# The further units of the large mixtures, moved from behind the last unit to behind the tenth

## The chip, the cores and the metric

The kernel runs on one core of a Trainium2 chip. The metric is the device time of one execution in microseconds (us). PE is the matrix engine (PEld its weight loads), DVE, ACT and POOL the vector, scalar and general engines; SP only issues DMAs here.

## The reference

Two transformer blocks over 512 tokens of width 1024. The first has one mixture of 16 experts, the second two layers with a mixture of 64 experts each. The large mixture, cut to what matters:

```python
def hier_moe(h, w_rg, b_rg, w_re, b_re, w_gate, w_up, w_down, ws_gate, ws_up, ws_down, w_sg):
    """Top-1 group, then top-2 experts inside the group; plus gated shared expert."""
    gl = (xt @ w_rg + b_rg).astype(jnp.float32)
    g_sel = jnp.argmax(gl, axis=-1)
    el = (xt @ w_re + b_re).astype(jnp.float32).reshape(N, N_GROUPS, EXPERTS_PER_GROUP_2)
    top_v, top_i = lax.top_k(el_sel, TOP_K)
    gate = jax.nn.softmax(top_v, axis=-1) * p_sel[:, None]
    ...
    def expert_block(args):
        xb, e = args
        hid = jax.nn.silu(xb @ w_gate[e]) * (xb @ w_up[e])
        return hid @ w_down[e]
    ...
    y = jnp.zeros((N, D), xt.dtype).at[tok_sorted].add(out[dest] * gate_sorted[:, None])
    ys = (jax.nn.silu(xt @ ws_gate) * (xt @ ws_up)) @ ws_down
    y = y + jax.nn.sigmoid(xt @ w_sg) * ys
```

Each expert has three weights of 1 MB in float32 (gate and up 1024 x 256, down 256 x 1024). 512 tokens with two experts each are 1024 places, 16 an expert on average.

## The kernel before

The program is written by hand, engine by engine. Every engine has a line of instructions of its own (`P`, `V`, `A`, `G`, `S` for PE, DVE, ACT, POOL and SP), and each completed step raises that engine's semaphore by one. `at(...)` looks up the value that a labelled step reaches, and `wait_ge` waits for it. Nothing is scheduled by a tool: the order in the functions below is the order on the engine.

The three mixtures are `MO[0]` (16 experts, "first mixture"), `MO[1]` and `MO[2]` (64 experts, "second" and "third"). In the large ones a unit is four experts of up to 32 tokens each (`G_` = 4, `C` = 32), so that 16 regular units, numbers 0 to 15, cover the experts. Tokens that don't fit go to further units, numbers 16 to 23, each again four places for (expert, 32 tokens). How many of those places are filled is known only on the chip: `count_of` loads the number from SBUF into a register, and `overflow` nests the further units in conditions, unit 16 under `count > 0`, unit 17 inside it under `count > 4`, and so on.

```python
        with line.e.If(cond):
            body()
        with line.e.Else():
            line.skip(n0)
```

The Else raises the engine's semaphore by as many steps as the body has, so that later waits hold on both ways (`skip`, line 58; for a DMA's semaphore it first waits for what is in flight, line 75).

A unit's steps are: `gather_gp` fetches its tokens' rows (`XG`, three buffers); `turn` transposes them on PE, and DVE and ACT evict them with scale and bias (`XGT`, two buffers); `gate_up` multiplies with gate and up (64 matmuls each), ACT makes silu, DVE the product; `hidden` transposes that; `down` multiplies with the down weights (32 matmuls), ACT and DVE split the result in two parts; `where_ve` builds the one-hot matrix of the tokens' places; `combine` adds the unit to all 512 tokens with 16 matmuls, and DVE adds the eight banks to `XN` (four tiles of tokens, two halves each). Round n of the loop on PE does gate and up of unit n, then hidden, down and combine of unit n - 1, with the turn of unit n + 1 between down and combine. Some rounds have steps of the shared expert between (`SIDE`).

The weights come through a ring of eight places of 1 MB (`Turn`, `load`). A load waits until the product that used the place's last content is done. In round n SP issues down of unit n - 1, then gate and up of unit n + 1, four loads each, so that two groups of four are in the ring at a time.

Behind round 15 the last unit's hidden, down and combine follow, then `overflow`. What comes next (the norm of the mixture's result over four tiles, `tiles_ve`, `tiles_ac`) waits for the combine of unit 23, which in the usual case is reached by the skips.

## Time and profile before

| | us |
|---|---|
| median of 3 runs | 2783.58 |
| lowest and highest | 2779.4, 2784.33 |
| the profiled execution | 2785.36 |
| its span, first to last instruction | 2783.3 |
| PE busy | 2252.7 (81%) |
| DVE busy | 1304.7 (47%) |
| ACT busy | 839.6 (30%) |
| moved by DMA | 668.45 MB, mean 240 GB/s |

The second mixture's rounds lie between about 1190 and 1673 us of the span, the third's between about 2220 and 2765. The granted TensorE clock is 0.914 on average. A line L220 or L239 is that of a helper (`mm`, `tt`), so groups are told apart by their tiles and shapes: `PS<-ring,arena` with 128x256 are gate and up products, with 128x512 and 32 matmuls down products, `PS<-second` with 128x512 combine products. The rows that matter are in a section below.

### The profile page before, as it was taken

How to read it: one execution, taken by the hardware profiler on the slowest of the kernel's cores; microseconds unless marked ns; L12 is line 12 of the kernel's file. 1: busy time of each engine (PE TensorE's matmuls, PEld its weight loads, DVE VectorE, ACT ScalarE, POOL GpSimd, SP SyncE). 2: the span in 40 equal slices, each digit the busy share in tenths (PEclk: the TensorE clock that was granted, in tenths of full speed). 3: DMA queues.
4: the chain of work that ended last, by engine and by line, in shares of the span. 5: the costliest groups of instructions: out<-in, count | busy, mean ns of one | idle time of the engine just before them, and what ended most of it. 6: DMA issues, size and time to landing. Idle time of an engine off the chain costs nothing. (4 is left out here: it accounts for less than half of the span.)

```text
span 2783.3 us, 43214 instructions
## 1 busy us (share of the span) xinstructions
PE 2252.7 (81%) x18058; PEld 1598.8 (57%) x18058; DVE 1304.7 (47%) x2048; ACT 839.6 (30%) x1372; POOL 193.6 (7%) x205
## 2 busy tenths in 40 slices
PE   4999998886996799886768666899988888768764
PEld 3977776885774589543334335677766744334332
DVE  3268787544222544542334336576545643233334
ACT  4167777221222523311111114444322411111112
POOL 2000100101001000100000000111101100000000
PEclk8999999997998799998889987999999999889887
DMA  7257776436885323799999972211112699999992
GB/s 286 84 189 230 230 230 220 47 119 243 311 324 188 121 91 122 290 385 393 415 408 414 404 286 85 61 47 40 47 47 106 223 377 416 405 412 414 408 396 93
DMA packets 210860, 668.45 MB, mean 240 GB/s; under 512 B 23693, under 2 KB 122710, under 8 KB 153814
## 3 DMA queue, kind: packets, MB, share of 16 engines
q1 hardware_dynamic: 195574, 625.04, 60.2%
q0 software_dynamic: 9648, 20.51, 2.2%
q10 hardware_dynamic: 5424, 19.93, 1.8%
q8 instruction: 149, 2.44, 0.4%
q14 instruction: 65, 0.53, 0.1%
HBM read 655.95 MB, written 23.62 MB: 244 GB/s over the span
## 5 line engine op out<-in xcount | busy, mean ns | idle before, releaser
L220 PE MATMUL PS<-second 128*128 128x256 f32 (+1 forms) x4944 | 940.9, 348 | 91.1 <-DVE second L250 53.9
L220 PE MATMUL PS<-ring,arena 128*32 128x256 f32 (+4 forms) x7424 | 756.7, 463 | 257.7 <-DMA ring<-in_moe_w_down 130.3
L220 PEld LDWEIGHTS PS<-second 128*128 128x128 f32 x4944 | 767.9, 194 | 243.4 <-DVE second L250 65.1
L220 PEld LDWEIGHTS PS<-ring,arena 128*32 128x32 f32 (+3 forms) x7424 | 403.2, 130 | 563.2 <-issue 394.6
L232 ACT ACTIVATE arena<-PS 128x512 f32<-128x512 f32 (+1 forms) x305 | 150.6, 494 | 698.4 <-PE PS L220 549.2
L220 PE MATMUL PS<-arena 128*64 128x64 f32 (+8 forms) x1728 | 301.7, 357 | 33.1 <-DVE arena L239 11.1
L220 PEld LDWEIGHTS PS<-arena 128*128 128x128 f32 (+4 forms) x1728 | 171.1, 167 | 144.0 <-issue 92.0
L239 DVE TENSOR_TENSOR second<-ring,second 128x1024 fp32r<-128x1024 f32 (+1 forms) x88 | 142.6, 1621 | 190.9 <-ACT second L232 185.9
L232 ACT ACTIVATE second<-PS,arena 128x512 fp32r<-128x512 f32 x66 | 45.4, 688 | 612.7 <-PE PS L220 611.6
L239 DVE TENSOR_TENSOR arena<-arena,PS 128x256 f32<-128x256 f32 (+1 forms) x83 | 43.5, 524 | 397.2 <-PE PS L220 396.0
L239 DVE TENSOR_TENSOR arena<-PS,arena 128x512 f32<-128x512 f32 x281 | 193.9, 690 | 71.4 <-PE PS L220 45.2
L232 ACT ACTIVATE arena<-arena 128x512 f32<-128x512 f32 (+5 forms) x239 | 169.0, 707 | 154.1 <-DVE arena L239 61.0
L228 PE MATMUL PS<-ident,arena 128*128 128x128 f32 x919 | 140.2, 299 | 88.0 <-ACT arena L232 53.4
L250 DVE SCALAR_TENSOR_TENSOR second<-PS,arena,second 128x512 fp32r<-128x512 f32 x66 | 49.6, 751 | 318.1 <-ACT second L232 314.7
L228 PEld LDWEIGHTS PS<-ident,arena 128*128 128x128 f32 x919 | 114.8, 154 | 143.9 <-issue 47.5
L239 DVE TENSOR_TENSOR arena<-arena 128x512 f32<-128x512 f32 (+9 forms) x290 | 177.4, 612 | 34.2 <-ACT arena L232 16.7
L232 ACT ACTIVATE second<-ring 128x1024 fp32r<-128x1024 f32 (+1 forms) x88 | 120.5, 1370 | 214.1 <-PE PS L220 209.0
L258 DVE COPY arena<-PS 128x512 f32<-128x512 f32 (+4 forms) x156 | 82.5, 529 | 186.3 <-PE PS L220 132.8
L232 ACT ACTIVATE arena<-PS,small 128x128 f32<-128x128 f32 (+1 forms) x212 | 99.7, 470 | 137.7 <-PE PS L228 129.1
L2242 POOL DMA_INDIRECT arena<-xn_d,arena x51 | 50.8, 997 | 965.2 <-PE PS L228 776.9
L246 DVE TENSOR_SCALAR arena<-PS,small 128x128 f32<-128x128 f32 (+1 forms) x212 | 88.0, 415 | 27.0 <-PE PS L228 15.0
L220 PE MATMUL PS<-ring 64*64 64x64 f32 (+3 forms) x1792 | 77.2, 233 | 11.6 <-DVE ring L239 9.4
(160 smaller groups left out, 1215.6 us busy)
## 6 DMA issues: line engine op xcount, KB each, us to landing
ring<-in_moe_w_down SPq DMA_DIRECT2D x148, 1024.0 KB, 9.9
ring<-in_moe_w_up SPq DMA_DIRECT2D x146, 1024.0 KB, 10.0
ring<-in_moe_w_gate SPq DMA_DIRECT2D x140, 1024.0 KB, 11.5
ring<-in_ada_w SPq DMA_DIRECT2D x48, 1024.0 KB, 5.4
ring<-in_w_mod SPq DMA_DIRECT2D x24, 1024.0 KB, 6.5
ring<-in_gdn_in_w SPq DMA_DIRECT2D x32, 512.0 KB, 4.1
ring<-in_hg_w_in SPq DMA_DIRECT2D x24, 512.0 KB, 6.9
ring<-in_conv_in_w SPq DMA_DIRECT2D x12, 1024.0 KB, 5.2
```

What stands on the lines that cost most here:

```text
L220: return P.e.matmul(o, l, r, start=st, stop=sp)
L228: return P.e.transpose(o, i, ident[:, :])
L232: A.e.activation(o, i, f, **kw).then_inc(*A.mark(*label))
L239: V.e.tensor_tensor(o, a, b, op).then_inc(*V.mark(*label))
L246: V.e.tensor_scalar(o, a, s1, s2, op0, op1).then_inc(*V.mark(*label))
L250: V.e.scalar_tensor_tensor(o, a, s, b, op0, op1).then_inc(*V.mark(*label))
L258: V.e.tensor_copy(o, a).then_inc(*V.mark(*label))
L2242: G.e.indirect_dma_start(out=XG[n % 3][0:m.G_ * m.C], out_offset=None, in_=xn_d, in_offset=bass.IndirectOffsetOnAxis(ap=m.idx[0:m.G_ * m.C ...
```

## The change

For the two large mixtures (`K` = 9) the further units are no longer behind round 15 but in round 9, behind the combine of unit 8. Unit 9 has its gate and up products by then; its hidden, down and combine come in round 10 as before, behind the condition. The turn of unit 10, which stood between down and combine of unit 8, now stands behind the condition too, since the further units use the buffers of even units (`par`). `same_before`, `xg_of` and `xg_before` say which unit had a buffer last. On SP the loads of a further unit arrive on semaphores of their own (`d_more_w`), and behind every depth of the nesting stands a copy of unit 10's gate and up loads, with the waits that fit that depth (`further_sp`). The norm waits for unit 15 and tile by tile, and nothing is conditional behind round 15. The first mixture is as before.

```diff
+            self.K = 9 if i else None
...
+    def par(m, n):
+
+        return n % 2 if m.K is None or n < m.NS else (m.K + 1) % 2
+
+    def same_before(m, n, d=2):
+
+        if m.K is not None and n >= m.NS:
+            return n - 1 if n > m.NS else m.K - 1
+        if m.K is not None and n == m.K + d - 1:
+            return m.NB - 1
+        return n - d if n >= d else None
...
+    def further_sp(m, turn, count):
+
+        first = turn.n % 8
+        more = Turn([turn.which[(first + i) % 8] for i in range(8)], turn.held)
+
+        def go_on(j):
+            arrived, held, n, passed = {i: a.n for i, a in state["ring"].items()}, dict(turn.held), turn.n, dict(S.passed)
+            moe_load(m, turn, m.K + 1, (0, 1))
...
+        def rest(j):
+            if j == m.NV:
+                return go_on(j)
+            passed, held = dict(S.passed), dict(turn.held)
+            with S.e.If(count > m.G_ * j):
+                moe_load_more(m, more, m.NS + j, count, state["further"][m.i - 1])
+                after = rest(j + 1)
+            turn.held.clear()
+            turn.held.update(held)
+            S.passed = dict(passed)
+            with S.e.Else():
+                after = go_on(j)
...
-            if 0 < n < m.NP - 1:
+            if n == m.K:
+                further_sp(m, turn, count_of(m, S))
+            elif 0 < n < m.NP - 1:
                 moe_load(m, turn, n + 1, (0, 1))
...
-            S.wait_ge(at("ps", "cm", m.i, m.NB - 1, 3, 1))
+            S.wait_ge(at("ps", "cm", m.i, m.NS - 1, 3, 1))
...
+        def one(n):
+            turn_pe(m, n)
+            gate_up_pe(m, n)
+            last(n)
+
+        def last(n):
+            hidden_pe(m, n)
+            down_pe(m, n)
+            if m.shared:
+                combine_pe(m, n)
...
-            if m.shared and n + 1 < m.NP:
+            if m.shared and n + 1 < m.NP and n != m.K:
                 turn_pe(m, n + 1)
             if m.shared and n:
                 combine_pe(m, n - 1)
+            if n == m.K:
+                overflow(m, P, count_of(m, P), one)
+                turn_pe(m, n + 1)
...
+        if m.K is not None:
+            last(m.NP - 1)
+            return
...
-            if m.shared and n + 1 < m.NP:
+            if m.shared and n + 1 < m.NP and n != m.K:
                 turn_ve(m, n + 1)
             if m.shared and n:
                 combine_ve(m, n - 1)
+            if n == m.K:
+                overflow(m, V, count_of(m, V), one)
+                turn_ve(m, n + 1)
+            if m.shared and n:
                 where_ve(m, n)
...
-            A.wait_ge(at("ev", "cm", m.i, m.NB - 1, t, 1) if m.shared else at("mix", m.i, t))
+            A.wait_ge(at("ev", "cm", m.i, m.NS - 1, t, 1) if m.shared else at("mix", m.i, t))
...
         for n in range(m.NP):
+            if m.K is not None and n == m.K + 3:
+                overflow(m, G, count_of(m, G), lambda u: gather_gp(m, u))
             gather_gp(m, n)
```

The order on three engines shows it. PE in round 9 of the third mixture, before (`ident` rows are transposes: 2 of hidden, 8 of a turn; `second` is combine of unit 8; the row with 32x256 behind it is gate of unit 10):

```order
843 L228 MATMUL PS<-ident,arena 128x128 x2
844 L220 MATMUL PS<-ring,arena 32x512 x16
845 L228 MATMUL PS<-ident,arena 128x128 x8
846 L220 MATMUL PS<-second 128x512 x16
847 L220 MATMUL PS<-ring,arena 32x256 x32
```

The same place in the changed kernel, with the first further unit:

```order
843 L230 MATMUL PS<-ident,arena 128x128 x2
844 L222 MATMUL PS<-ring,arena 32x512 x16
845 L222 MATMUL PS<-second 128x512 x16
846 L1474 TENSOR_LOAD arena
847 L1474 ISA x2
848 L1451 COMPARE_AND_BRANCH
849 L230 MATMUL PS<-ident,arena 128x128 x8
850 L222 MATMUL PS<-ring,arena 32x256 x64
851 L230 MATMUL PS<-ident,arena 128x128 x2
852 L222 MATMUL PS<-ring,arena 32x512 x16
853 L222 MATMUL PS<-second 128x512 x16
854 L1451 COMPARE_AND_BRANCH
```

The eight transposes of unit 10 have left row 845 and stand behind all eight further units; those in row 849 are unit 16's.

DVE there, before (TENSOR_SCALAR is the eviction of unit 10's turn, the eight TENSOR_TENSOR the adds of unit 8):

```order
1395 L250 SCALAR_TENSOR_TENSOR second<-PS,arena,second 128x512 x2
1396 L246 TENSOR_SCALAR arena<-PS,small 128x128 x4
1397 L239 TENSOR_TENSOR arena<-PS,arena 128x512 x8
1398 L239 TENSOR_TENSOR second<-iota,arena 128x512
1399 L239 TENSOR_TENSOR arena<-arena,PS 128x256
```

And of the change, the way into the condition and the way out behind the eighth further unit:

```order
1395 L252 SCALAR_TENSOR_TENSOR second<-PS,arena,second 128x512 x2
1396 L241 TENSOR_TENSOR arena<-PS,arena 128x512 x8
1397 L1474 TENSOR_LOAD arena
1398 L1474 ISA x2
1399 L1451 COMPARE_AND_BRANCH
...
1454 L241 TENSOR_TENSOR arena<-PS,arena 128x512 x8
1455 L1451 UNCONDITIONAL_BRANCH
1456 L1453 UNCONDITIONAL_BRANCH x8
1457 L248 TENSOR_SCALAR arena<-PS,small 128x128 x4
1458 L241 TENSOR_TENSOR second<-iota,arena 128x512
1459 L241 TENSOR_TENSOR arena<-arena,PS 128x256
```

Unit 10's eviction has moved from ahead of the adds to behind them and behind the branch.

SP in round 9, before, with its waits (down of unit 8, gate and up of unit 10):

```order
1034 L295 DMA ring<-in_moe_w_down 128x2048 [waits pe_done]
1035 L295 DMA ring<-in_moe_w_down 128x2048 x3
1036 L295 DMA ring<-in_moe_w_gate 128x2048 [waits pe_done]
1037 L295 DMA ring<-in_moe_w_gate 128x2048 x3
1038 L295 DMA ring<-in_moe_w_up 128x2048 [waits pe_done]
1039 L295 DMA ring<-in_moe_w_up 128x2048 x3
```

And of the change: down of unit 8 and the branch, then the last two copies of unit 10's loads, that behind one further unit (1714 to 1716) and that without any (1718 to 1721):

```order
1071 L297 DMA ring<-in_moe_w_down 128x2048 x3
1072 L1474 TENSOR_LOAD arena
1073 L1474 ISA x2
1074 L1561 COMPARE_AND_BRANCH
...
1714 L297 DMA ring<-in_moe_w_gate 128x2048 [waits pe_done]
1715 L297 DMA ring<-in_moe_w_gate 128x2048 x3
1716 L297 DMA ring<-in_moe_w_up 128x2048 x4
1717 L1567 UNCONDITIONAL_BRANCH
1718 L297 DMA ring<-in_moe_w_gate 128x2048 [waits pe_done]
1719 L297 DMA ring<-in_moe_w_gate 128x2048 x3
1720 L297 DMA ring<-in_moe_w_up 128x2048 [waits pe_done]
1721 L297 DMA ring<-in_moe_w_up 128x2048 x3
```

In row 1714 the wait is for the further unit's down product, whose weights hold the places; the ups behind it wait for nothing more.

## Rows read from the trace of the kernel before

**Rows 1.** 450 us of the second mixture (us, engines busy, PEclk, DMA share, GB/s)

```profile
1200.00:1650.00 450.00, 327.99 (x2760) 168.49 (x2759) 154.81 (x255) 52.13 (x99) 10.05 (x11) 0.90 0.99 405
```

**Rows 2.** The line of the gathers, third mixture

```profile
L2242 POOL DMA_INDIRECT arena<-xn_d,arena x17: 987/989/1033, 2211.3 to 2611.8; - x17
```

**Rows 3.** Timeline, third mixture's end (start us, us, engine, line, op, tiles, idle before)

```profile
2724.22 3.96 PE L220 MATMUL PS<-second 128*128 128x512 f32 x16 [2.50 <-DVE second L250]
2725.00 6.26 DVE L239 TENSOR_TENSOR arena<-PS,arena 128x512 f32<-128x512 f32 x8 [0.83 <-PE PS L220]
2732.09 1.75 DVE L246 TENSOR_SCALAR arena<-PS,small 128x128 f32<-128x128 f32 x4
2734.05 8.73 PE L220 MATMUL PS<-ring,arena 128*32 128x256 f32 x128 [4.81 <-DVE arena L246]
2739.55 1.55 SPq L295 DMA_DIRECT2D ring<-in_moe_w_down  x2
2749.19 6.22 PE L220 MATMUL PS<-ring,arena 128*32 128x512 f32 x32 [5.43 <-SPq L77]
2760.88 4.67 DVE L239 TENSOR_TENSOR arena<-PS,arena 128x512 f32<-128x512 f32 x6 [0.16 <-PE PS L220]
2769.78 1.28 DVE L250 SCALAR_TENSOR_TENSOR arena<-arena,small 128x1024 f32<-128x1024 f32 x1 [4.22 <-ACT small L232]
```

**Rows 4.** Timeline, second mixture's end

```profile
1668.97 4.67 DVE L239 TENSOR_TENSOR arena<-PS,arena 128x512 f32<-128x512 f32 x6 [0.16 <-PE PS L220]
1677.82 1.28 DVE L250 SCALAR_TENSOR_TENSOR arena<-arena,small 128x1024 f32<-128x1024 f32 x1 [4.18 <-ACT small L232]
```

**Rows 5.** Branches and DVE's skip, second mixture's end (ns min/median/max, first to last)

```profile
L1448 PEldq COMPARE_BRANCH  x1: 3392/3392/3392, 1668.9 to 1668.9; - x1
L1448 DVEq COMPARE_BRANCH  x1: 63/63/63, 1673.0 to 1673.0; - x1
L58 DVEq EVENT_SEMAPHORE  x1: 21/21/21, 1676.0 to 1676.0; - x1
```

**Rows 6.** SP's branch; queues in 1637.6:1641.4 and 1641.4:1642; SP's first line out of it

```profile
L1448 SPq COMPARE_BRANCH  x1: 53/53/53, 1637.6 to 1637.6; - x1
q1 hardware_dynamic: 212, 1.55, 99.0%
...
q14 instruction: 1, 0.01, 3.2%
L77 SPq EVENT_SEMAPHORE  x1: 17/17/17, 1645.8 to 1645.8; - x1
```

**Rows 7.** SP's branch at 2749.3, then the instruction queue in 2750.3:2750.9

```profile
L1448 SPq COMPARE_BRANCH  x1: 45/45/45, 2749.3 to 2749.3; - x1
q14 instruction: 1, 0.01, 4.5%
```

**Rows 8.** Timeline, second mixture, tenth to eleventh unit

```profile
1461.30 4.19 PE L220 MATMUL PS<-second 128*128 128x512 f32 x16 [1.47 <-DVE second L250]
1466.40 3.66 PE L220 MATMUL PS<-ring,arena 128*32 128x256 f32 x64 [0.90 <-DVE arena L239]
1470.11 1.87 SPq L295 DMA_DIRECT2D ring<-in_moe_w_down  x4
1474.47 3.66 PE L220 MATMUL PS<-ring,arena 128*32 128x256 f32 x64 [0.78 <-DMA ring<-in_moe_w_up]
```

**Rows 9.** Timeline, third mixture, tenth to eleventh unit

```profile
2519.56 4.18 PE L220 MATMUL PS<-second 128*128 128x512 f32 x16 [1.47 <-DVE second L250]
2532.53 3.66 PE L220 MATMUL PS<-ring,arena 128*32 128x256 f32 x64 [0.59 <-DMA ring<-in_moe_w_up]
2543.18 5.13 PE L220 MATMUL PS<-ring,arena 128*32 128x512 f32 x32 [3.14 <-DMA ring<-in_moe_w_down]
```

**Rows 10.** Landings of the four loads issued 1470.1 to 1471.4 (stream running)

```profile
DMA to landing us min/median/max: 6.7/9.8/12.8
```

**Rows 11.** Landings of the two loads issued 2721.9 and 2723.2 (nothing in flight)

```profile
DMA to landing us min/median/max: 4.8/6.0/7.3
```

More of the change, by code:

```diff
@@ L190, in fresh @@
         state["d"] = {n: Arrive(s, marks) for n, s in d_sem.items()}
+        state["further"] = [{i: Arrive(s, marks) for i, s in enumerate(row)} for row in d_more_w]
         state["comb"] = [Arrive(s, marks) for s in d_comb]
@@ L288, in unit, with load @@
         return a.rearrange("p (k n) -> p k n", k=k)
-    def load(turn, src, k, done, *label, n=2048):
+    def load(turn, src, k, done, *label, n=2048, arrive=None):
         slot_of[label], before = turn.take(done)
@@ L294, in load @@
             S.wait_ge(at(*before))
-        S.e.dma_start(unit(*label, k=k, n=n), src).then_inc(*state["ring"][slot_of[label]].next("ld", *label))
+        S.e.dma_start(unit(*label, k=k, n=n), src).then_inc(*(arrive or state["ring"])[slot_of[label]].next("ld", *label))
     def cols_of(w, c0):
@@ L1500, in done_with, with moe_load_more @@
         return ("ps", "down", m.i, n) if w == 2 else ("ps", "gu", m.i, n, w)
-    def moe_load_more(m, turn, n, count):
-        ring_ = [state["ring"][i] for i in range(8)]
+    def moe_load_more(m, turn, n, count, arrive=None):
+        arrivals = [(arrive or state["ring"])[i] for i in range(8)]
         for w in range(3):
@@ L1514, in fetch, with set_back @@
                         src = wt[bass.ds(e, 1)].rearrange("a (p k) n -> p (a k) n", p=128)
-                    load(turn, src, k, done_with(m, n, w), "m", m.i, n, w, h)
+                    load(turn, src, k, done_with(m, n, w), "m", m.i, n, w, h, arrive=arrive)
                 if h:
-                    maybe(S, count > j, fetch, *ring_)
+                    maybe(S, count > j, fetch, *arrivals)
                 else:
                     fetch()
+    def further_sp(m, turn, count):
[4 more added lines that the diff above has]
+            moe_load(m, turn, m.K + 1, (0, 1))
+            after = {i: a.n for i, a in state["ring"].items()}, dict(turn.held), turn.n
+            set_back(arrived, held, n)
+            S.passed = passed
+            return after
+        def set_back(arrived, held, n):
+            for i, a in state["ring"].items():
+                a.n = arrived[i]
+            turn.held.clear()
+            turn.held.update(held)
+            turn.n = n
+        def rest(j):
[5 more added lines that the diff above has]
+                after = rest(j + 1)
+            turn.held.clear()
+            turn.held.update(held)
+            S.passed = dict(passed)
+            with S.e.Else():
+                after = go_on(j)
+            S.passed = passed
+            return after
+        set_back(*rest(0))
     SIDE = (1, 2, 1, 2, 2, 1, 2, 1, 0, 2, 2, 2, 2)
@@ L1582, in moe_sp @@
                 router_sp(MO[m.i + 1])
-        count = count_of(m, S)
         moe_load(m, turn, m.NP - 1, (2,))
-        overflow(m, S, count, lambda n: moe_load_more(m, turn, n, count), *(state["ring"][i] for i in range(8)))
+        if m.K is None:
+            count = count_of(m, S)
+            overflow(m, S, count, lambda n: moe_load_more(m, turn, n, count), *(state["ring"][i] for i in range(8)))
         if m.shared:
-            S.wait_ge(at("ps", "cm", m.i, m.NB - 1, 3, 1))
+            S.wait_ge(at("ps", "cm", m.i, m.NS - 1, 3, 1))
         else:
@@ L2076, in moe_ve, with one, last @@
                 next(more)
+        def one(n):
+            if m.shared:
+                where_ve(m, n)
+            turn_ve(m, n)
+            gate_up_ve(m, n)
+            last(n)
+        def last(n):
+            hidden_ve(m, n)
+            down_ve(m, n)
+            if m.shared:
+                combine_ve(m, n)
         for n in range(m.NP):
@@ L2095, in moe_ve @@
                 more_places_ve(m, n + 1)
-        count = count_of(m, V)
-        hidden_ve(m, m.NP - 1)
-        for _ in more:
-            pass
-        down_ve(m, m.NP - 1)
-        if m.shared:
-            combine_ve(m, m.NP - 1)
-        def one(n):
-            if m.shared:
-                where_ve(m, n)
-            turn_ve(m, n)
-            gate_up_ve(m, n)
-            hidden_ve(m, n)
-            down_ve(m, n)
-            if m.shared:
-                combine_ve(m, n)
-        overflow(m, V, count, one)
+        if m.K is None:
+            count = count_of(m, V)
+        last(m.NP - 1)
+        if m.K is None:
+            overflow(m, V, count, one)
         def mix(t):
@@ L2191, in moe_ac, with one @@
         turn_ac(m, 0)
+        def one(n):
+            turn_ac(m, n)
+            gate_up_ac(m, n)
+            if m.K is None:
+                tables()
+            down_ac(m, n)
         for n in range(m.NP):
@@ L2196, in moe_ac @@
             if n == m.NP - 1:
-                for _ in more:
-                    pass
                 tables()
@@ L2203, in moe_ac @@
                 down_ac(m, n - 1)
-            if m.shared and n + 1 < m.NP:
+            if m.shared and n + 1 < m.NP and n != m.K:
+                turn_ac(m, n + 1)
+            if n == m.K:
+                overflow(m, A, count_of(m, A), one)
                 turn_ac(m, n + 1)
@@ L2252, in moe_gp @@
         for n in range(m.NP):
+            if m.K is not None and n == m.K + 3:
+                overflow(m, G, count_of(m, G), lambda u: gather_gp(m, u))
             gather_gp(m, n)
```

76 lines of the change are left out of this document (35 added, 41 removed).

## The prediction, made before the change was timed

> **What bounds the kernel now.** I read the stages first, then the two ends of the mixtures, then the two places where the change puts the condition. (I count units from one here: the tenth is number 9 in the code.) In 450 us inside the second mixture the DMA engines are busy 0.99 of the time at 405 GB/s, and PE for 328 us [rows 1]. So a mixture of 64 experts is a stream of weights: 16 units of 12 loads of 1 MB. The products follow it; each up product and each down product in the middle starts when a DMA releases it [rows 8, 9]. Time is lost there only if the stream stops. The ring has room for eight loads, and a group of four is issued when a product frees its places, so the product that matters is the eleventh unit's gate product: its end issues the tenth unit's down loads. In the second mixture it starts at 1466.4, the loads are issued at 1470.1, and the loads in flight have landed when the up product starts at 1474.5 [rows 8]. The stream therefore has a lead of about 4 us at this point.
>
> How many further units run is in the gathers: 17 in the third mixture, which is 16 units and one further one [rows 2]. That one unit fetches two experts (the loads of down stand there as two [rows 3]). In the second mixture none runs: its end goes from the last adds to the norm.
>
> **The ends, what goes away.** In the third mixture the last regular unit's eight adds end at 2725.00 + 6.26 = 2731.26; the further unit's at 2760.88 + 4.67 = 2765.55 [rows 3]. The further unit is 34.3 us of a chain in which nothing overlaps: transposes, evictions, 128 gate and up products in 8.73 us, down loads issued only at 2739.55, down products at 2749.19, combine, adds. Behind the adds stand 4.2 us to the first step of the norm, at 2769.78 [rows 3]. The second mixture has the same 4.2 us without a further unit: adds end at 1668.97 + 4.67 = 1673.64, norm at 1677.82 [rows 4]. They are a jump and a square. DVE branches at 1673.0 over the code of the units not taken and comes out at 1676.0, 3.0 us later and 2.4 us after its last add; only then is the mark reached that ACT waits for [rows 5]. In the changed kernel ACT waits for each tile's own adds; the first tile's two are done before the last six begin at 1668.97 [rows 4], so its square lies beside those. DVE goes from the last add straight to the norm. The steps behind follow DVE, the waits in them being short. I credit all of it: 4.2 + 4.2 + 34.3 = 42.7 us. What is late next is the chain of norms itself, which is unchanged.
>
> **The middle of the second mixture, condition not met.** Before, the eleventh unit's tokens are turned ahead of the ninth unit's combine products and evicted beside them, so the gate product starts 0.9 us behind these [rows 8]. Now the eleventh turn stands behind the branch. The ninth unit's combine products start at 1461.3; the adds start 0.8 later (2725.00 against 2724.22 [rows 3]) and take 6.3, to 1468.3. The evictions no longer stand ahead of the adds. Then the jump: 2.4 us after the adds if it costs what it costs at the end. But there no weights are moving. Under the stream SP branched at 1637.6, and up to 1641.4 the queues show only weights; the instruction packet comes in 1641.4 to 1642 [rows 6]. With idle DMA the packet came 1.0 to 1.6 us after the branch at 2749.3 [rows 7]. So a jump under the stream waits 2.2 to 3.4 us more for its code; I take 2.7. Then four evictions of 1.75 and the start of the product, 2.0 from 2732.09 to 2734.05 [rows 3], and 0.1 for the step between: the gate product starts at 1468.3 + 2.4 + 2.7 + 2.1 = 1475.5 in place of 1466.4. PE jumps too, for 3.4 us from 1668.9 at the end [rows 5]. Here it branches near its combine products' end at 1465.5, so with the code's 2.7 it is out before 1472 and its eight transposes are done before DVE is ready for them; it then stands for 3 to 4 us. After 4.8 us of standing the gate half took 5.4 us (2734.05 to the loads issued at 2739.55 [rows 3]) where it takes 3.66 in the flow [rows 8]; I take 5.4. The down loads are issued at 1480.9. Nothing is in flight by then (1474.5), so the stream starts anew: 4.8 us for the first load [rows 11], and 2.5 for each of three more. The 2.5 is (12.8 - 6.7 + 1.3) / 3 from four loads issued over 1.3 us [rows 10]. They have landed at 1480.9 + 12.3 = 1493.2. Before, the last was issued at 1471.4 and took 12.8: 1484.2 [rows 10]. Loss 9.0 us. The stream is full behind it, so nothing makes this up.
>
> The eleventh unit's gate and up loads now stand in SP's branches. SP jumps right behind the issue of the ninth unit's four down loads, which are 10 us of stream at 2.5 each, longer than a jump of 5.7; I put it at nothing, and what it would cost without that cover is 5.7 less the lead of 2.3 that a load alone has (4.8 - 2.5). ACT's skip and POOL's cost nothing: the twelfth unit's gather is in place two units ahead, and the thirteenth's now waits for PE to pass, still over a unit ahead.
>
> **The middle of the third mixture, one further unit.** The same chain as at the end runs here, with the same empty DMA behind it, because its loads come in twos and wait for places: ups for the ninth unit's down products, downs for its own gate products. I lay the end over the middle. Combine ends at 2728.18 there and at 2519.56 + 4.18 = 2523.74 here [rows 3, 9], a shift of 204.4. The further down products (2749.19 + 6.22 = 2755.4) end at 2551.0. Only then may the eleventh unit's gate and up loads go, since their places are held by the further down weights: eight loads at once. The gates have landed at 2551.0 + 12.3 = 2563.3, the ups at 2573.3. DVE's adds end at 2765.55 - 204.4 = 2561.1; jump, code, eviction: 2561.1 + 2.4 + 2.7 + 2.1 = 2568.3. The gate product, 5.4 us, ends at 2573.7, the tenth unit's downs are issued just after the stream ran dry, and they have landed at 2586.0. Before they had at 2543.2, where the down product starts on their DMA [rows 9]. Loss 42.8 us. The two weights fetched cost nothing more than this: they lie inside it.
>
> **The sum.** 9.0 + 42.8 - 42.7 = +9.1 us, on the profiled execution's 2785.4 us (its span 2783.3 and 2.1 around it), so 2794.5. That execution lies 1.8 above the median of the three runs, 2783.6; against the median the forecast is 2792.7 us, slower by 0.33%. The bounds of the unknown costs: the jump at idle price in both places gives the first rival. A gate product of 3.66 in place of 5.4 takes 1.7 off in either mixture, 3.4 together. The jump's upper end is SP's own: it was out by 1645.8 at the latest, 8.2 us after its branch, of which a wait for a landing may be a part [rows 6]; that is the third rival.
>
> **A rule.** The row shows that the time of a jump is the time of a packet of instructions [rows 6, 7]. The Trainium skill, Runtime: NRT & Kernel Launch, section Instruction fetch mechanics, says that a taken branch whose target isn't in the fetched window forces a DMA fetch before execution goes on. It speaks against this change: there is one such jump on DVE in each mixture before and after, but it leaves a place where no weights move for one where they fill every engine. By the rule and idle DMA alone the sum would be that of the first rival; with a full queue in front of the fetch it is the forecast.
>
> **The rivals.** First, the jump costs in the middle what it costs at the ends. Second mixture: 1475.5 - 2.7 = 1472.8, issue 1478.2, landed 1490.5, loss 6.3. Third: gate product from 2565.6 to 2571.0, 2.3 us before the ups have landed, which is just a load's lead, so the stream goes on: 2573.3 + 10 = 2583.3, loss 40.1. Sum +3.7, 2787.3 us. For it: each jump measured out in full was of this price. Against: the one under the stream [rows 6].
>
> Second, faster: the stream catches up. Behind the tenth unit's downs 64 loads are left in each mixture (gate and up of five units, down of six). At 405 GB/s a load of 1.05 MB takes 2.59 us; those of rows 10 came every 2.47. If the detour left the ring in better step, so that all 64 came at 2.47, each mixture would win 7.7 us back, and 9.1 - 15.4 gives -6.3, 2777.3 us. It decides from 2.52 us a load on, where the sum is zero. Against: the DMA engines are busy 0.99 already [rows 1], and what lies between is gathers and the engines' own pace, which the change leaves.
>
> Third, much slower: the jump under the stream costs 8.2 us in place of 5.7. Then 2.5 more in each mixture, +14.1, 2797.7 us.
>
> **Chances.** The forecast 0.52, first rival 0.25, catching up 0.08, costly jump 0.12, the rest 0.03. A difference under 0.2% (5.6 us) isn't told from none. Slower by more: most of the forecast, all of the costly jump, a little of the first rival: 0.62. Within: most of the first rival and the forecast's low end with gate products of 3.66: 0.30. Faster: 0.08. The range goes from just under the first rival with gate products of 3.66 (2784) to above the costly jump: 2782 to 2800.
>
> **What would show it.** In the second mixture DVE's skip 5 us behind its adds in the middle (2.4 for the first rival), the tenth unit's downs landing some 9 us later than before against the unit ahead, and the norm right behind the last add at both ends. In the third, eight loads issued when the further down products end, some 31 us behind the start of the ninth unit's combine products, and no instruction of a further unit behind the sixteenth. I am wrong if the distance from the tenth unit's down products to the mixture's last adds shrinks, or if the eleventh unit's loads are issued before the further down products end.

## The result, and the profile after

| | before | changed |
|---|---|---|
| median, us | 2781.53 (4 runs, 2779.40 to 2784.33) | 2797.31 (4 runs, 2794.03 to 2800.00) |
| ratio to before | | 1.0058, 95% interval 1.0045 to 1.0072 |
| the profiled execution, its span | 2785.36, 2783.3 | 2794.03, 2792.1 |
| PE, DVE, ACT busy, us | 2252.7, 1304.7, 839.6 | 2256.4, 1304.5, 836.7 |
| moved by DMA | 668.45 MB | 668.43 MB |
| ratio in a second round of runs (8 of the changed kernel) | | 1.0043, 95% interval 1.0029 to 1.0057 |

The change makes the kernel slower, by 12 to 16 us. The forecast was +9.1 us: the direction and the stages came true, but one wait was missing in them, and the size was too small by 3 to 7 us. The first round's +16 lies even above the third rival's +14.1; that rival's mechanism, a jump of 8.2 us, is in no profile, as the rows below show, so a time near its number says nothing for it. The two profiled spans differ by only 8.8 us. The reader has to see why: the ninth unit's down products of the second mixture, ahead of everything that was changed there, start at 1453.47 before and at 1448.61 after, so 4.9 us of difference belong to the execution and not to the change. Single executions of one kernel differ by up to 17 us in what follows, so I compare distances inside one profile. A few executions, of 3171 us and more, stand far above all others of their kernel and are left out of the medians and ratios.

The timeline of the changed kernel, second mixture, from the ninth unit's down products (start us, us, engine, line, op, tiles, idle before and what ended it):

```profile
1448.61 5.34 PE L222 MATMUL PS<-ring,arena 128*32 128x512 f32 x32 [3.43 <-DMA ring<-in_moe_w_down]
1456.44 3.93 PE L222 MATMUL PS<-second 128*128 128x512 f32 x16 [2.50 <-DVE second L252]
1457.21 6.26 DVE L241 TENSOR_TENSOR arena<-PS,arena 128x512 f32<-128x512 f32 x8 [0.82 <-PE PS L222]
1467.74 1.94 PE L230 MATMUL PS<-ident,arena 128*128 128x128 f32 x8 [7.37 <-DVEq L58]
1469.72 1.75 DVE L248 TENSOR_SCALAR arena<-PS,small 128x128 f32<-128x128 f32 x4 [6.25 <-PE PS L230]
1472.05 5.78 PE L222 MATMUL PS<-ring,arena 128*32 128x256 f32 x64 [2.37 <-DVE arena L248]
1477.89 2.04 SPq L297 DMA_DIRECT2D ring<-in_moe_w_down  x4
1491.59 3.64 PE L222 MATMUL PS<-ring,arena 128*32 128x512 f32 x32 [2.69 <-DMA ring<-in_moe_w_down]
```

Its branches, and the ways out of them (line 58), on PE and DVE (duration in ns, first and last start):

```profile
L1451 PEldq COMPARE_BRANCH  x1: 6105/6105/6105, 1459.4 to 1459.4; - x1
L1451 DVEq COMPARE_BRANCH  x1: 63/63/63, 1463.4 to 1463.4; - x1
L58 PEldq EVENT_SEMAPHORE  x1: 51/51/51, 1465.6 to 1465.6; - x1
L58 DVEq EVENT_SEMAPHORE  x1: 21/21/21, 1467.6 to 1467.6; - x1
```

And the stretches around them (us, engines busy, granted clock, DMA share, GB/s):

```profile
1455.00:1468.00 13.00, 4.18 (x18) 3.21 (x19) 6.82 (x10) 0.41 (x1) 0.99 (x1) 0.80 0.89 363
1468.00:1478.00 10.00, 7.63 (x73) 4.57 (x72) 2.33 (x5) 1.93 (x5) 0.99 (x1) 0.58 0.28 75
```

The timeline answers to [rows 8] of before, the branches to [rows 5]. From 1468 to 1478 the DMA engines are busy 0.28 of the time, and the granted clock is 0.58, between its two levels: the stream stands.

The row to read twice is that of the eight transposes. PE was out of its own jump at 1465.6, but they start at 1467.74, released by DVE's line 58. Then transposes, evictions and the gate product follow one another: 4.4 us from DVE's skip to the product.

The third mixture, the same places, and its end (against [rows 9] and [rows 3]):

```profile
2513.17 5.34 PE L222 MATMUL PS<-ring,arena 128*32 128x512 f32 x32 [2.56 <-DMA ring<-in_moe_w_down]
2545.91 6.43 PE L222 MATMUL PS<-ring,arena 128*32 128x512 f32 x32 [4.88 <-SPq L77]
2552.40 2.15 SPq L297 DMA_DIRECT2D ring<-in_moe_w_gate  x4
2554.60 1.98 SPq L297 DMA_DIRECT2D ring<-in_moe_w_up  x4
2567.44 1.94 PE L230 MATMUL PS<-ident,arena 128*128 128x128 f32 x8 [7.06 <-DVEq L58]
2571.66 5.52 PE L222 MATMUL PS<-ring,arena 128*32 128x256 f32 x64 [2.28 <-DVE arena L248]
2577.24 2.24 SPq L297 DMA_DIRECT2D ring<-in_moe_w_down  x4
2589.60 3.64 PE L222 MATMUL PS<-ring,arena 128*32 128x512 f32 x32 [1.34 <-DMA ring<-in_moe_w_down]
...
2761.99 5.92 PE L222 MATMUL PS<-ring,arena 128*32 128x512 f32 x32 [4.34 <-DVE arena L260]
2773.25 1.06 ACT L234 ACTIVATE arena<-arena 128x1024 f32<-128x1024 f32 x1 [3.87 <-DVE arena L241]
2773.38 4.67 DVE L241 TENSOR_TENSOR arena<-PS,arena 128x512 f32<-128x512 f32 x6 [0.16 <-PE PS L222]
2778.15 1.29 DVE L252 SCALAR_TENSOR_TENSOR arena<-arena,small 128x1024 f32<-128x1024 f32 x1
```

The eight loads of the eleventh unit go out at the further down products' end, as forecast. At the end the norm's first step starts 0.1 us behind the last add, and ACT's square lies beside the adds.

Distances between starts of down products, from such rows of each profile (the kernels other than the first two are explained below; in the third mixture the distance from the ninth to the tenth holds the further unit where it runs there):

| us | before | changed | again | only second | only third | early turn | short |
|---|---|---|---|---|---|---|---|
| second, 9th to 10th | 30.9 | 43.0 | 43.3 | 43.1 | 31.1 | 40.2 | 36.3 |
| second, 10th to 16th | 173.3 | 172.1 | 170.8 | 174.4 | 172.4 | 171.3 | 175.9 |
| third, 9th to 10th | 31.4 | 76.4 | 74.4 | 30.3 | 75.8 | 74.1 | 71.1 |
| third, 10th to 16th | 173.3 | 172.4 | 170.7 | 171.0 | 172.4 | 169.8 | 174.9 |
| third, 16th to the end | 66.9 | 30.1 | 29.5 | 66.5 | 29.1 | 28.8 | 29.1 |

### The profile page after: what moved, and what is told of

It is laid out like the page before. It is cut to its first block and busy times, and to the rows that moved or that the text cites. A ratio compares the mean times of both kernels' runs of the same rounds, so it can differ in the third digit from the quotient of the medians.

```text
span 2792.1 us, 43185 instructions
## 1 busy us (share of the span) xinstructions
PE 2256.4 (81%) x18058; PEld 1600.1 (57%) x18058; DVE 1304.5 (47%) x2048; ACT 836.7 (30%) x1370; POOL 193.8 (7%) x205
## 2 busy tenths in 40 slices
DMA packets 210857, 668.43 MB, mean 239 GB/s; under 512 B 23693, under 2 KB 122710, under 8 KB 153814
## 5 line engine op out<-in xcount | busy, mean ns | idle before, releaser
L248 DVE TENSOR_SCALAR arena<-PS,small 128x128 f32<-128x128 f32 (+1 forms) x212 | 87.9, 415 | 37.8 <-PE PS L230 25.9
```

What stands on the lines that cost most here:

```text
L248: V.e.tensor_scalar(o, a, s1, s2, op0, op1).then_inc(*V.mark(*label))
```

## Experiments: each mixture by itself

```diff
-            self.K = 9 if i else None
+            self.K = 9 if i == 1 else None
```

The kernel with only the third mixture changed has `i == 2` there.

> Only the second mixture has the condition in its round 9; the third is as before. The theory (each mixture pays on its own: in the middle the stream stops, at the end the jump no longer stands ahead of the norm): from the profile of the changed kernel, second mixture, ninth to tenth unit's down products 43.0 us against 30.9 before (+12.1), its tenth to sixteenth -1.1, its end -4.6. Sum +6.4 us against the kernel before, and the third mixture's distances stay those of before (31.4 and 66.9). Rival (the loss is of the whole program, its longer code or another step of the ring, and not of the places named): the sum is not +6.4 but near the full +15 or near zero, and the third mixture's distances move too.

Measured: 2787.55 us, ratio 1.0023 (1.0013 to 1.0033), +6.4 us. The middle is 43.1, the third mixture's distances are within 2.3 us of before (30.3, 171.0 and 66.5), which is what profiles of one place scatter by.

> Only the third mixture has the condition in its round 9; the second is as before. The theory: ninth to tenth unit's down products 76.4 us against 31.4 (+45.0), tenth to sixteenth -0.8, end 30.1 against 66.9 (-36.8). Sum +7.4 us against the kernel before. Rival: as in the kernel with the second alone; and if the tail's gain was smaller in the changed kernel only because its clock was lower there (the last unit's down and combine products took 5.92 and 5.32 us against 5.34 and 3.96), the end gives back 38 to 39 and the sum is +5 to +6.

Measured: 2783.49 us, ratio 1.0008 (0.9997 to 1.0019), +2.2 us with an interval of -0.8 to +5.3. The theory's +7.4 lies outside it. In the profile the stages are as the theory has them: 75.8, 172.4 and 29.1 give +44.4 - 0.9 - 37.8 = +5.7. So the places are confirmed and the sum is not, by 2 to 5 us. The end gave back 37.8, near the 38 to 39 of the second rival, whose +5 to +6 the profile has too; the measured time reaches down from there.

> The changed kernel once more, beside more runs of the kernel before, since the second mixture alone cost 6.4 us and the third alone 2.2, together 8.6, where four runs of the whole had given 15.8. If the two mixtures pay each on its own, the whole is their sum within what single profiles scatter: +8 to +14 us. Rival (something that only both together have): again near +16.

Measured: 2794.50 us, 1.0043 (1.0029 to 1.0057), +12 us. The two mixtures alone sum to +8.6, with an uncertainty of about 4. Whether the whole costs more than its parts these runs can't tell.

## Experiment: the eleventh turn ahead of the condition

```diff
-            if m.shared and n + 1 < m.NP and n != m.K:
+            if m.shared and n + 1 < m.NP:
                 turn_pe(m, n + 1)
...
                 overflow(m, P, count_of(m, P), one)
-                turn_pe(m, n + 1)
```

The same on DVE and ACT; the further units' turned tokens go to the buffer that the tenth unit has left.

> The changed kernel, but the eleventh unit's turn (transposes and evictions) stands ahead of the ninth unit's combine as in the kernel before; the further units use the other of the two buffers of turned tokens, which the tenth unit has left. The theory (PE, out of its own jump, stood for DVE's skip, because the bank of the turn was last held by a step that DVE reaches only by its skip; then transposes 1.94, evictions 1.75 and the start of the product followed in a row, 4.4 us from DVE's skip to the gate product): those 4.4 shrink to 0.5, DVE's adds begin 1.1 later since the eviction stands ahead of them again, so the gate product comes 2.8 earlier: ninth to tenth down product 43.0 to 40.2 in the second mixture. In the third the down loads of the tenth unit are issued behind ups that land at 2578.4 anyway, so there 76.4 to 75.4. Sum -3 to -4 us against the changed kernel. Rival 1 (PE waited only for its own jump): the gate product comes right behind PE's own skip, 6 us earlier, -6 in the second mixture and -7 in all. Rival 2 (the transposes and evictions lay beside something else that ends as late, such as the landing of weights): no difference.

Measured: 2788.80 us, 1.0028 (1.0015 to 1.0041): 4 to 8 us below the changed kernel by the ratios, whose intervals overlap with that of its second round. The middle of the second mixture is 40.2 as expected; the third's 74.1 can't be told from 76.4 and 74.4. The rows that decide between the theory and the first rival, second mixture (the two skips, then the product):

```profile
L58 PEldq EVENT_SEMAPHORE  x1: 51/51/51, 1469.1 to 1469.1; - x1
L58 DVEq EVENT_SEMAPHORE  x1: 21/21/21, 1471.1 to 1471.1; - x1
```

```profile
1471.22 5.97 PE L222 MATMUL PS<-ring,arena 128*32 128x256 f32 x64 [8.30 <-DVEq L58]
```

PE is out of its jump 2 us before, and starts 0.1 us behind DVE's skip. Of the 4.4 us 0.1 is left. That PE waits for DVE's skip, and not only for its own jump, is shown. Why it does is read from the code (the bank of its next step was last taken by a further unit); the kernel further below, in which that step has banks of its own, bears it out.

## Experiment: a jump over an eighth of the code

```diff
+            self.NV = self.NV if i == 0 else 1
             self.NB = self.NS + self.NV
```

> The changed kernel with one further unit in the large mixtures instead of eight nested ones: units 17 to 23, which no token of this data reaches, are left out, so the branch goes over an eighth of the code. The theory (a jump costs the fetch of code that is far away): PE, DVE and ACT still jump over one unit's code (some 200 rows of PE, 29 of DVE). If DVE's target is near enough to be there already, DVE's 4.2 us of the second mixture fall to under 1, and ninth to tenth down product goes from 43.0 to about 39.5; PE's jump stays at its 6 us, and if PE is then the later of the two, to 41. In the third mixture the way out is one branch instead of two: 2 to 3 us less. Sum -4 to -6 us against the changed kernel. Rival (any taken branch under the stream costs the same, whatever its distance): DVE's skip stays 4 us behind its branch in both mixtures, sum within 1 us of the changed kernel.

Measured: 2785.81 us, 1.0015 (1.0003 to 1.0027): 8 to 12 us below the changed kernel, more than expected, since PE's jump went too. Branches and skips, second mixture:

```profile
L1452 PEldq COMPARE_BRANCH  x1: 378/378/378, 1455.6 to 1455.6; - x1
L1452 DVEq COMPARE_BRANCH  x1: 63/63/63, 1459.6 to 1459.6; - x1
L58 DVEq EVENT_SEMAPHORE  x1: 21/21/21, 1460.2 to 1460.2; - x1
```

DVE comes out 0.5 us behind its branch instead of 4.2, PE's branch takes 0.38 in place of 6.1. That the price is the same whatever the distance is ruled out: over one unit's code the branch is nearly free under the stream too. The Trainium skill, Runtime: NRT & Kernel Launch, section Instruction fetch mechanics, has the stall of a taken branch for a target that is not in the fetched window; these rows agree in that the near target has next to none. (Distance isn't all of it: a later kernel jumps over seven units' code in 0.7 us.) Of the second mixture's 12.1 us 6.7 are gone. The other 5.4 I put down to what stands in a row there with any condition: turn, eviction and a gate product from standing (5.77 us here too); no run takes that apart.

## Experiments: the condition where its engines wait for weights

If a jump costs only what it delays, it should be free where PE and DVE stand for the down weights. Round n has such a place between the eviction of unit n - 1's hidden and its down products. The further units then need other buffers (hidden's transposed result of unit n - 1 is still to be used) and other places for weights, which late in the mixture are there: the shared expert's.

```diff
-            self.K = 9 if i else None
+            self.K = 14 if i else None
...
+            if n == m.K:
+                overflow(m, P, count_of(m, P), one)
             if n:
                 down_pe(m, n - 1)
...
+                more = slots(8, 11, 18, 19, 13, 17, 8, 11, 18, 19, 13, 17)
```

> The condition stands in round 14, not behind a combine but between the eviction of unit 13's hidden and its down products, where in the kernel before PE stands 6.8 us and DVE 13 us for the down weights (second mixture, 1602.9 to 1609.7 and 1603.5 to 1616.5). The further units' weights go to places outside of the ring that are free this late, so SP's branches need no copies. Unit 13's one-hot matrix is made behind the condition. The theory (a jump under the stream costs what it delays of the products that issue loads, and nothing where its engine waits for weights anyway): second mixture, PE's jump of 6.1 and DVE's of 4.2 lie in those waits; 14th to 15th unit's down products stay within 1 us of before, and the end gives 4.6 back: -4 us. Third: the further unit's gates land 5 us behind unit 13's downs and its ups 10 behind, its downs are issued at its gate product's end; its chain ends before the 14th unit's down products, whose end issues the sixteenth unit's ups, 28 us later than before; the end gives 36.8 to 38.5 back: -10 us. Sum -14 us against the kernel before, some 2767. Rival 1 (a jump costs its 4 to 6 us wherever it stands): second mixture +6 at the place, sum -8. Rival 2 (the third mixture's stream stands as long as in round 9): +45 there, sum +3.

Measured: 2782.85 us, 1.0008 (0.9995 to 1.0021): no gain where 14 us were expected. Branch and skip on DVE in the second mixture, and the 14th unit's down products:

```profile
L1451 DVEq COMPARE_BRANCH  x1: 63/63/63, 1596.5 to 1596.5; - x1
L58 DVEq EVENT_SEMAPHORE  x1: 21/21/21, 1602.3 to 1602.3; - x1
1602.46 6.01 PE L222 MATMUL PS<-ring,arena 128*32 128x512 f32 x32 [6.80 <-DVEq L58]
```

PE stands 6.80 us there as it did before (6.78), but for another reason: before, a load ended the wait, here DVE's skip does. So the jump of 5.8 us wasn't covered by the wait for weights; it ended last. The 14th's distance from the 13th is 33.8 us against 31.8 before, +2.0; in one profile that is little (the kernels with no condition at this place have 29.9 to 33.3), but the kernel with the condition in round 15 has the same +2.0 at its place, 33.3 us where all others have 30.4 to 31.7, and there the last of the four down loads had landed at 1637.2, DVE's skip came at 1638.6 and PE started at 1638.7. It is the wait of the changed kernel once more: PE needs a mark that DVE reaches only by its skip.

In the third mixture, from the 13th unit's down products to the 14th's, it is 73.7 us where before it is 31.1; I had expected 28 more and it is 42.6, near the second rival's 45, whose sum of +3 lies within what was measured. The timeline of that stretch says why:

```profile
2648.05 1.55 SPq L297 DMA_DIRECT2D arena<-in_moe_w_gate  x2
2663.69 6.17 PE L222 MATMUL PS<-arena 128*32 128x256 f32 x64 [8.74 <-SPq L77]
2664.36 1.53 SPq L297 DMA_DIRECT2D arena<-in_moe_w_up  x2
2673.57 1.54 SPq L297 DMA_DIRECT2D arena<-in_moe_w_down  x2
2682.27 5.34 PE L222 MATMUL PS<-arena 128*32 128x512 f32 x32 [3.55 <-SPq L77]
2685.72 1.99 SPq L297 DMA_DIRECT2D ring<-in_moe_w_gate  x4
2699.43 5.37 PE L222 MATMUL PS<-ring,arena 128*32 128x512 f32 x32 [5.37 <-DVEq L58]
```

The gates were issued at 2648, the ups only at 2664, though nothing held their places any longer (the kernel without these waits, below, issues them 3 us behind the gates). Where SP skips the load of an empty place, `skip` waited for the arrivals of all places, those in flight among them.

> As the kernel with the condition in round 14, but in round 15, between the eviction of unit 14's hidden and its down products. Second mixture: PE stands only 4.9 us there in the kernel before (1636.1 to 1641.0), so a jump of 6.1 shows with 1.2; no load waits behind it; the end gives 4.6 back: -3.4 us. Third: gates land 5 us behind unit 14's downs, the further down weights are issued at the gate product's end into a stream that has run dry, then unit 15's behind them; the further chain ends some 30 us behind unit 14's weights, and unit 14's and 15's down, combine and adds follow, 33 us: the last add comes as late as the further unit's in the kernel before. Sum -3 us by the theory. Rival (the jump costs its 6 us wherever it stands): +2.

Measured: 2785.72 us, 1.0011 (0.9997 to 1.0024), +3 us with an interval of -1 to +7. The theory said -3 and lies outside. In the second mixture DVE's skip came last, as told above. In the third it is 121.3 us from the 14th unit's down products to the end against 114.6 before. The same waits in SP's skips are in this kernel; what part they have in the 6.7 us was not taken apart.

```diff
     def skip(self, e, before):
-        if before:
+        if before and self.n > before:
             e.wait_ge(self.sem, 16 * before)
```

> As the kernel with the condition in round 14, but where SP skips the load of an empty place it waits only for the semaphore that it raises, no longer for the arrival of every load that is still in flight. In that kernel's third mixture SP stood from 2649.8 to 2663.3 in such waits before the further unit's ups could be issued (2664.4), and from 2682.4 to 2685.1 before the fifteenth unit's gates... (2685.7). The theory (those 43 us between the 13th and 15th unit's down products above the 31 of before are a chain in which the loads are issued one group behind the other's landing): ups issued at 2650.5 land by 2668, downs issued at the gate product's end by 2677, down product 5.5 us earlier: 73.7 us to 68, sum -5.5 us. Rival (the further unit's products themselves are the chain, the loads not): no change.

Measured: 2779.02 us, 0.9993 (0.9979 to 1.0007), 4 us below the kernel with the waits by the ratios, whose intervals overlap. The distance fell from 73.7 to 68.1, as expected, and the ups go out right behind the gates (timeline, same stretch):

```profile
2649.18 1.55 SPq L297 DMA_DIRECT2D arena<-in_moe_w_gate  x2
2652.20 1.53 SPq L297 DMA_DIRECT2D arena<-in_moe_w_up  x2
2664.26 9.58 PE L222 MATMUL PS<-arena 128*32 128x256 f32 x128 [8.86 <-SPq L77]
2670.60 1.55 SPq L297 DMA_DIRECT2D arena<-in_moe_w_down  x2
2679.05 5.56 PE L222 MATMUL PS<-arena 128*32 128x512 f32 x32 [4.23 <-SPq L77]
2696.42 5.40 PE L222 MATMUL PS<-ring,arena 128*32 128x512 f32 x32 [5.40 <-DVEq L58]
```

What is left, 37 us more than the 31.1 of before, is as much as the end gives back (37 us): a further unit is one chain of products and evictions, and while it runs the regular units' down products, which free the ring, stand behind it. I take that to hold for every place with regular loads behind it; rounds 9 and 14 were tried. So the further unit belongs where no regular load is left.

## A kernel that beats both

The condition goes back to the end, but between the last unit's hidden and its down products, where DVE stands 6.9 us in the kernel before. The last down products take the two banks of the shared expert, which no further unit has, so PE passes without DVE's skip. The further weights go to places outside of the ring, issued right behind the last downs, and the norm waits tile by tile as in the change.

```diff
+            count = count_of(m, P)
+            hidden_pe(m, m.NP - 1)
+            overflow(m, P, count, one)
+            down_pe(m, m.NP - 1)
+            combine_pe(m, m.NP - 1)
...
+        if m.K is not None and n == m.NS - 1:
+            turn = state["side"]
         b2 = take(turn, "down", m.i, n, 0), take(turn, "down", m.i, n, 1)
```

> A kernel made from what the runs so far say: the condition stands at the end of the large mixtures again, so that no load of a regular unit waits behind it, but between the eviction of the last unit's hidden and its down products, where DVE stands 6.9 us in the kernel before (1657.4 to 1664.3), not behind the last add. The last down products take banks that no further unit uses, so PE needs not wait for DVE's skip. The further units' weights go to places outside of the ring and are issued right behind the last unit's down loads, with the skip that waits only for what it raises; the norm waits for the last unit tile by tile. The theory: second mixture: middle as before, end gives 4.2 to 4.6 back. Third: gates land 5 us behind the last unit's downs (2710.1 in the kernel before), ups 10, downs by 2727.5; further down products 2727.5 to 2733, combine to 2739.5, adds to 2742.5, DVE out of its jump at 2745.5, last unit's down products 2743 to 2748.5, its adds end at 2758 where the further unit's ended at 2765.6, and no 4.2 behind: -11.8. Sum -16 us against the kernel before, some 2765. Rival 1 (a jump delays its 3 to 6 us wherever it stands): sum -8 to -10. Rival 2 (the six further loads or the wait for them hold the last unit back): third gives back only the 4.2 of its end, sum -8.

Measured: 2767.63 us, 0.9952 (0.9936 to 0.9969), -13 us by the ratio; on another chip:

> The kernel with the condition between the last unit's hidden and its down products once more, on another chip: it took 0.9952 of the time before. If that was the kernel, 0.993 to 0.998 again; if it was those runs, near 1.

Measured: 2764.24 against 2778.80 us, 0.9948 (0.9928 to 0.9968). From the first of these profiles, DVE's branch and skip at the second mixture's end:

```profile
L1451 DVEq COMPARE_BRANCH  x1: 63/63/63, 1656.3 to 1656.3; - x1
L58 DVEq EVENT_SEMAPHORE  x1: 21/21/21, 1659.1 to 1659.1; - x1
```

And its timeline there and at the third's end:

```profile
1656.77 3.64 PE L222 MATMUL PS<-ring,arena 128*32 128x512 f32 x32 [2.38 <-DVE arena L260]
1661.26 1.60 DVE L252 SCALAR_TENSOR_TENSOR second<-PS,arena,second 128x512 fp32r<-128x512 f32 x2 [1.25 <-ACT second L234]
...
2718.02 10.05 PE L222 MATMUL PS<-arena 128*32 128x256 f32 x128 [4.40 <-DVE arena L248]
2724.84 1.53 SPq L297 DMA_DIRECT2D arena<-in_moe_w_down  x2
2733.53 5.67 PE L222 MATMUL PS<-arena 128*32 128x512 f32 x32 [4.48 <-SPq L77]
2742.48 6.26 DVE L241 TENSOR_TENSOR arena<-PS,arena 128x512 f32<-128x512 f32 x8 [0.83 <-PE PS L222]
2748.08 5.23 PE L222 MATMUL PS<-ring,arena 128*32 128x512 f32 x32 [2.45 <-DVE arena L241]
2749.14 0.69 DVE L241 TENSOR_TENSOR second<-iota,arena 128x512 fp32r<-128x512 f32 x1 [0.40 <-DVEq L58]
2763.17 1.28 DVE L252 SCALAR_TENSOR_TENSOR arena<-arena,small 128x1024 f32<-128x1024 f32 x1
```

DVE's jump lies beside the last down products now and delays nothing: PE starts them at 1656.77, 2.3 us ahead of DVE's skip, which it could not while their banks were shared, and DVE then still waits 1.25 us for ACT. From the ninth unit's down products to the norm it is 220.9 us in the second mixture (1449.8 to 1670.7) where it was 224.3 (1453.5 to 1677.8 [rows 4]): -3.4. In the third mixture the norm starts at 2763.17 where it was 2769.78 [rows 3], with the ninth unit's down products at the same time in both profiles (2511.8 and 2511.7): -6.6, where I expected -11.8. That is 10 of the 13 us; the interval reaches from 9 to 18. The profile from the other chip has 216.4 us for the second mixture's stretch, -8.0, and 251.3 for the third's from the ninth unit's down products to the norm (251.4 in the first, 258.1 before), -6.8: the third's gain comes again, the second's has some 5 us of scatter in it.

In the third mixture DVE's adds end at 2748.74 and its next step starts 0.40 us later. It branches at 2748.1 over the code of seven units and is out by 2748.8, 0.7 us behind the branch, and so in all three profiles of this form; at the end of the kernel before the same jump over seven units takes 3.1 us. Why it is nearly free here is open: the distance is about the same. The further unit's down products came 6 us later than I had them (2733.5 for 2727.5): its gate and up products took 10.05 us, and its down loads waited for the gate product. That wait was then taken away:

```diff
-            more = slots(8, 11, 18, 19, 13, 17, 8, 11, 18, 19, 13, 17)
+            more = slots(8, 11, 18, 19, 13, 17, 8, 11, *(turn.which[(turn.n + i) % 8] for i in range(4)))
```

> As that kernel, but the further unit's down weights go to the four ring places that the fifteenth unit's down products leave (at 2704.6 of its span) and not to those that wait for the further unit's gate product (issued 2724.84, landed 2733.3, with the down products starting at 2733.53, 4.5 us after the last step ahead of them). The theory (that group of loads ends last there): they land by 2723, the down products start right behind the eviction of hidden at 2729.6, and the end comes 3.9 us earlier, in the third mixture alone. Rival (the last unit's or another chain is as late): no change.

Measured: 2761.15 us, 0.9944 (0.9924 to 0.9965), 3.1 us below the kernel without it by the medians on the same chip and 1 by the ratios; their intervals overlap, so the times alone don't show it. The profiles do: from the ninth unit's down products to the norm the third mixture takes 245.2 us where it took 251.3, -6.1 for an expected -3.9, and the further unit's down products start 0.5 us behind DVE's eviction, and not on a load.

```profile
2716.24 3.64 PE L222 MATMUL PS<-ring,arena 128*32 128x512 f32 x32 [0.52 <-DVE arena L260]
```

## Why the forecast was right in kind and too small

**The middle of the second mixture: 9.0 forecast, 12.1 measured.** The step that failed is the sentence that PE's "eight transposes are done before DVE is ready for them". I compared the two jumps and forgot the bank: the turn's bank was last taken by the last further unit, so its release is a mark that DVE reaches only by its skip. The transposes therefore begin when DVE is out, and from standing they take 1.94 us. I had 2.1 us from skip to product; it was 4.4, +2.3. The eleventh turn ahead of the condition shows it. The rest: DVE's skip came 4.2 us behind the adds and not 5.1 (-0.9), the gate product took 5.8 and not 5.4 (+0.4; it took 5.0 to 6.0 in the profiles with a condition there), the down loads landed some 13.6 us after their issue (1477.89, with the product that waits for them at 1491.59) and not 12.3 (+1.3; other profiles have 12.3 and 13.7). Together 3.1.

**The jump's price was right in its cause and rough in its size.** I took 5.7 us for a jump under the stream. DVE's were 4.2 and 5.6, PE's 6.1 and 5.8. DVE's went with the DMA share beside it: 3.1 us at 0.03 (the third mixture's end before), 4.2 at 0.72 (the second mixture's middle, where the stream runs dry during the jump), 5.0 at 0.78 (only the second changed), 5.6 at 1.01 (the third's middle). That agrees with the queue in front of the fetch on which the forecast was built. The first rival (the price of the ends) would have had 3.0; the costly jump of 8.2 had its source in SP's row [rows 6], which held a wait, as I had warned: it stands at 1645.8, right behind the landing of a down load at 1645.81. The longest jump in any profile is PE's 6.8 (only the third changed).

**The middle of the third mixture: 42.8 forecast, 45.0 and 43.0 measured** (76.4 and 74.4 less 31.4). The same missing wait, +2.3 us from skip to product, where 2.1 had been put and it was 4.4. The claim that eight loads go at once at the further down products' end held (2552.40 and 2554.60). That DMA waits inside `skip` hold loads back I had not seen; here they cost nothing, as the loads' places came free later anyway.

**The ends: -42.7 forecast.** In the third mixture I had -38.5; the profiles give -36.8 to -38.1. In the second I had -4.2; from the last down products to the norm it is 20.2 us before (1657.63 to 1677.82 [rows 4]) and 15.0 after (1663.68 to 1678.64), of which 1.2 lie ahead of the last add, where down and combine products happened to run slower before; the 4.1 behind it are the forecast's 4.2. What was to be late next, the chain of norms, is unchanged.

**Catching up** did not happen: 10th to 16th is 170 to 176 us in all seven profiles, with and without the change.

With the wait for DVE's skip in it the sum would have been 9.1 + 2 x 2.3 = +13.7 us. The two rounds of runs say +12 and +16.

## What to carry to other kernels

A condition costs its engine the jump and costs every other engine the wait for marks that are reached only by the skip: look at who held each buffer last on the branch that is not taken, and give the step behind it a buffer which that branch doesn't touch. Put the jump where its engine waits for something else, and for longer than the jump takes. A rare, serial piece of work gets dearer under a saturated stream if it holds places that the stream needs; it belongs behind the last regular load, with its own loads already under way.

## What the runs showed of the hardware

- The price of a branch hangs on the distance and on the DMA traffic: over seven or eight units' code 2.8 to 3.3 us on DVE and 3.3 to 3.8 on PE with little on the queues, 4.2 to 6.4 and 5.1 to 6.8 under the weights' stream; over one unit's code under the stream 0.5 on DVE and 0.4 on PE. One place doesn't fit: DVE's 0.7 us over seven units in the kernel that beats both.
- A product right behind a standing PE is slow: the eleventh unit's gate product took 5.0 to 6.0 us behind these waits and 3.66 in the flow, with a granted clock of 0.58 in the ten microseconds around it in the changed kernel, between the levels of 1.2 and 2.4 GHz.
- Four loads issued into an empty stream had landed 12.3 us (one further unit in place of eight) and 13.7 us (early turn) after the first was issued.
